# A seventh weight slot in the first two jobs of a streaming-encoder block

### Which function is being tuned?

```python
def _swiglu(h, w_in, w_out):
    gate, up = jnp.split(h @ w_in, 2, axis=-1)
    return (jax.nn.silu(gate) * up) @ w_out

mod = (c_act @ w_cond[layer] + b_cond[layer])[:, None, :]  # (B,1,9D)
sh1, sc1, gt1, sh2, sc2, gt2, sh3, sc3, gt3 = jnp.split(mod, N_MOD, axis=-1)
# macaron half-step FFN 1
h = _rmsnorm(x, norm_pre[layer, 0]) * (1.0 + sc1) + sh1
y = _swiglu(h, ffn_w_in[layer, 0], ffn_w_out[layer, 0])
x = x + FFN_RES_WEIGHT * gt1 * _rmsnorm(y, norm_post[layer, 0])
# parallel head-group token mixing
...
# macaron half-step FFN 2
...
```

### What does the change do?

The ring of jobs 0 and 1 has seven slots instead of six, visited in the order of `RING7`. The new slot `fw6` lies over the first half of landing buffer 1; the prologue's cast of chunk 2 goes there and waits until VectorE's count is 8. Seven casts instead of six are issued in the prologue, and each later cast in job 0 waits for the chunk seven before it. The reloads of job 1 follow the same ring, seven chunks behind. The last five slots that jobs 2 and on take over are those of the same chunks as before.

```diff
+RING7 = (3, 4, 6, 0, 1, 5, 2)
...
-        d_fw = [Land(sem("fw%d" % i)) for i in range(6)]
-        d_fp = [Land(sem("fp%d" % i)) for i in range(6)]
-        d_wb = [Land(sem("wb%d" % i)) for i in range(6)]
+        d_fw = [Land(sem("fw%d" % i)) for i in range(7)]
+        d_fp = [Land(sem("fp%d" % i)) for i in range(7)]
+        d_wb = [Land(sem("wb%d" % i)) for i in range(7)]
...
         fw.append(at("fw5", [128, 2048], BF16, R + 45056))
+        fw.append(at("fw6", [128, 2048], BF16, R + 32768))
...
-        WB = {c: d_wb[c % 6].next() for c in range(NCHUNK)}
+        WB = {c: d_wb[c % 7].next() for c in range(NCHUNK)}
...
-                    slot = ("fw", p % (6 if j < 2 else 5))
+                    slot = ("fw", RING7[p % 7] if j < 2 else p % 5)
...
             def cast(c):
 
                 t, land, _ = FW[0, c]
-                if c < 6:
-                    k = (5, 6, 7, 7, 7, 7)[c]
+                if c < 7:
+                    k = (5, 6, 7, 7, 7, 7, 7)[c]
                     G_.wait_ge(d_stg[k].h, 16)
-                    if c == 5:
-                        G_.wait_ge(s_acc, 16)
+                    if c in (2, 5):
+                        G_.wait_ge(s_acc, {2: 8, 5: 16}[c])
                 else:
-                    free, value = released(0, c - 6)
+                    free, value = released(0, c - 7)
                     G_.wait_ge(free, value)
-                    G_.wait_ge(WB[c - 6][0], WB[c - 6][1])
+                    G_.wait_ge(WB[c - 7][0], WB[c - 7][1])
                 G_.dma_start(out=t[:, 0:width(c)], in_=wf_d[0, c, :, 0:width(c)]).then_inc(land, 16)
...
-            for c in range(6):
+            for c in range(7):
                 cast(c)
...
-                    if j == 0 and f + 6 < NCHUNK:
-                        cast(f + 6)
+                    if j == 0 and f + 7 < NCHUNK:
+                        cast(f + 7)
...
-                    if j == 0 and i == 1 and NF + 6 * nn + ci + 6 < NCHUNK:
-                        cast(NF + 6 * nn + ci + 6)
+                    if j == 0 and i == 1 and NF + 6 * nn + ci + 7 < NCHUNK:
+                        cast(NF + 6 * nn + ci + 7)
```

### What did one profiled run look like?

The page is one execution under the profiler, slowest core; times in us unless marked ns, Lnnn a source line. Parts: engine busy times, 40 slices in busy tenths (PEclk is TensorE's granted clock), DMA queues, the critical chain, the costliest instruction groups (busy, mean ns, idle before and its releaser), DMA issues.

```text
span 2513.0 us, 41549 instructions; the slowest of 8 cores (2480.7 to 2513.0 us)
## 1 busy us (share of the span) xinstructions
PE 2438.2 (97%) x13057; PEld 1169.3 (47%) x13314; DVE 1389.2 (55%) x2535; ACT 926.5 (37%) x1649; POOL 206.2 (8%) x292
## 2 busy tenths in 40 slices
PE   4999999999899999999999999999999999999998
PEld 2444444444444444444444444444444444444444
DVE  5752446545278377287386386386486475434243
ACT  2311221222444545445445445444444434222221
POOL 1001100000010110111101100100101001000000
PEclk9999889999999999999999999999999999999999
DMA  9999768869799889889889756666655755865653
GB/s 264 231 254 242 221 144 223 228 169 302 217 235 247 226 208 254 231 199 268 227 207 257 218 188 209 210 194 211 217 200 189 228 166 176 278 216 189 218 192 122
DMA packets 136306, 545.20 MB, mean 217 GB/s; under 512 B 16416, under 2 KB 18720, under 8 KB 123552
## 3 DMA queue, kind: packets, MB, share of 16 engines
q1 hardware_dynamic: 120688, 440.20, 54.7%
q0 software_dynamic: 6192, 43.00, 12.7%
q10 hardware_dynamic: 9216, 59.33, 7.7%
HBM read 516.78 MB, written 94.37 MB: 243 GB/s over the span
## 4 chain that ended last, share of the span: by engine, by line
PE 87%; DMA 7%; DVE 2%; issue 2%; ACT 0%; SPq 0%; DVEq 0%; POOL 0%; ACTq 0%; POOLq 0%
PE psum_all L598 22%; PE psum_all L558 21%; PE psum_all L574 21%; PE psum_all L627 4%; PE psum_all L724 4%; PE psum_all L620 4%; DMA wf_s<-fw 3%; PE psum_all L636 2%; DMA fw<-w_ffn 2%; PE psum_all L504 2%; DMA stg<-w_cond 1%; PE psum_all L638 1%; DVE Sf L1291 1%; DMA fw<-wf_s 1%; PE psum_all L612 1%
## 5 line engine op out<-in xcount | busy, mean ns | idle before, releaser
L598 PE MATMUL psum_all<-fw,act 128*128 128x512 bf16 x2252 | 539.8, 387 | 17.0 <-DMA fw<-w_ffn 5.0
L558 PE MATMUL psum_all<-hF,fw 128*128 128x512 bf16 x2240 | 543.8, 384 | 4.3 <-issue 1.3
L574 PE MATMUL psum_all<-hF,fw 128*128 128x512 bf16 x2234 | 543.7, 384 | 3.8 <-issue 1.3
L906 ACT ACTIVATE tg<-psum_all 128x512 f32<-128x512 f32 x352 | 209.9, 596 | 712.6 <-PE psum_all L558 695.3
L1174 DVE SCALAR_TENSOR_TENSOR tg<-tg,psum_all 128x512 f32<-128x512 f32 x352 | 240.7, 684 | 288.4 <-ACT tg L906 285.7
L598 PEld LDWEIGHTS psum_all<-fw,act 128*128 128x128 bf16 x2288 | 222.4, 99 | 284.4 <-issue 67.9
L558 PEld LDWEIGHTS psum_all<-hF,fw 128*128 128x128 bf16 x2288 | 220.5, 99 | 261.0 <-issue 34.9
L574 PEld LDWEIGHTS psum_all<-hF,fw 128*128 128x128 bf16 x2288 | 220.0, 99 | 260.3 <-issue 33.1
L1180 DVE SCALAR_TENSOR_TENSOR act<-tg,psum_all 128x512 bf16<-128x512 f32 x352 | 241.0, 685 | 81.2 <-PE psum_all L574 75.2
L1191 DVE TENSOR_TENSOR ob<-psum_all,G 128x512 f32<-128x512 f32 x112 | 74.8, 686 | 144.0 <-ACT tg L913 143.1
L913 ACT ACTIVATE tg<-psum_all 128x512 f32<-128x512 f32 x128 | 75.8, 599 | 197.0 <-PE psum_all L598 180.2
(11 more groups left out here) (162 smaller groups left out, 2389.2 us busy)
## 6 DMA issues: line engine op xcount, KB each, us to landing
fw<-wf_s SPq DMA_DIRECT2D x320, 512.0 KB, 6.9
mw<-wm_s ACTq DMA_DIRECT2D x53, 1024.0 KB, 9.7
fwe<-wf_s SPq DMA_DIRECT2D x96, 512.0 KB, 4.4
stg<-w_cond SPq DMA_DIRECT2D x36, 1024.0 KB, 15.7
xre<-x SPq DMA_DIRECT2D x40, 512.0 KB, 12.4
wf_s<-w_ffn POOLq DMA_DIRECT2D x17, 1024.0 KB, 15.3
fw<-w_ffn POOLq DMA_DIRECT2D x32, 512.0 KB, 13.9
wf_s<-fw SPq DMA_DIRECT2D x32, 512.0 KB, 20.4
```

What stands on the lines that cost most here:

```text
L558: mt = P.matmul(bank(b), lhsT=w3[:, kk, 0:128], rhs=h[:, kk, :], start=(kk == 0), stop=(kk == 7))
L574: mt = P.matmul(bank(b + 1), lhsT=w3[:, kk, 128:256], rhs=h[:, kk, :], start=(kk == 0), stop=(kk == 7))
L598: mt = P.matmul(bank(tt), lhsT=acts[i][:, f, tt * 128:(tt + 1) * 128], rhs=wt[:, (f - f0) * 512:(f - f0 + 1) * 512], start=(f == 0), stop= ...
L906: A.activation(out=tg[(gi - 1) % 2][:], in_=bank(2 * (p % 2)), func=AF.Tanh, scale=0.5).then_inc(s_tanh, 1)
```

### What were the times without the change?

| | before |
|---|---|
| time, median of 3 runs | 2490.54 us (2488.97 to 2529.09) |
| time of the profiled execution | 2514.03 us |
| its span (core 6, the slowest) | 2513.0 us |
| span of core 4 in the same execution | 2480.7 us |
| PE busy on core 6 | 2438.2 us (97%) |
| ACT / DVE / POOL busy | 926.5 / 1389.2 / 206.2 us |
| HBM traffic over the span | 243 GB/s |
| cast of a chunk, issue to landing, median | 13.9 us |
| write back of a chunk, issue to landing, median | 20.4 us |

### What happened to the run time?

About level: a run takes 0.2% less time than it did.

| | before | changed |
|---|---|---|
| time, median of 20 runs | 2490.72 us | 2485.76 us |
| lowest | 2488.37 us | 2483.18 us |
| ratio | | 0.998, 95% interval 0.9973 to 0.9987 |
| time of the profiled execution | 2514.03 us | 2483.35 us |
| its span, slowest core | 2513.0 us | 2482.3 us |

The kernel became 5.0 us faster, by the interval 3 to 7 us. The two profiled executions can't be subtracted as they stand: in that of before, cores 6 and 7 ran from 230 to about 390 us at a granted clock of 0.81 and ended 30 us behind the rest. The other six cores ended at about 2482 us before, as a mean, and the eight cores at 2479 us after.

A forecast was written before the change was run, and what follows sets the result against it. TensorE was taken to bound the kernel where the change acts, with one late weight near 223 us; 3.0 us counted of 2.4 to 5.0 us fewer waits gave 2490.5 - 3.0 = 2487.5 us, range 2480 to 2493 us.

The forecast's parts named there:

- What bounds the kernel: Job 0 before 220 us: TensorE is the bound, busy 38 to 39 of each 40 us, casts and write backs behind it.
- one late weight near 223 us: Output phase of job 0: TensorE waits for a cast, 5.0 us on core 6 and 2.4 us on core 4.
- the early seventh cast: Moves from after 60 us, DMA share 0.85 and some 6 us of DMA time unused, into the prologue.
- a chunk step sooner: Later casts of job 0: asked for about 7 us sooner, more than the 5.0 us the late one missed by.
- The sum: Whole kernel: 2.4 to 5.0 us fewer waits, 3.0 us counted, so 2490.5 - 3.0 = 2487.5 us.
- The wait that goes away: TensorE's wait for a cast near 223 us: 2.4 to 5.0 us fewer, of which 3.0 us was counted.
- The clock: Granted clock, 0.82 after 220 us on core 6: not touched by intent, no gain counted.
- The new wait on VectorE's count: Prologue, chunk 2's cast: should cost nothing, as that cast waits for the last landing buffer anyhow.
- The way to the other side: Full prologue: seventh cast, 1 MB at 248 GB/s, delays a weight or x tile 4 us; 2494 us, no separate chance given.
- The sums of the conditioning vectors: Their 8.2 us were to stay as they are.

### Why was the prediction right in its direction and short in its size?

**What bounds the kernel, right.** TensorE was said to bound job 0, with one late weight near 223 us in the output phase. In the traces of before it waits 2.4 to 5.0 us for casts there on the eight cores, 3.7 us as a mean; in the changed kernel no core waits for a cast between 64 and 320 us. The main cause of the 5.0 us is that this wait is gone, and with it a stretch at half clock behind it that cost some 1.3 us as a mean of the cores. With job 0's part of the change alone the ratio was 0.9981 (interval 0.9971 to 0.9992) and the mean span of the eight cores 5.0 us shorter, with job 1's part alone the ratio was 1.0003 (0.9993 to 1.0013).

**How the slot does it, half right.** The prediction named two things: the DMA engines lost some 6 us between 60 and 100 us, which the early seventh cast would use, and later casts are asked for a chunk step sooner. It took the second as the cure, and argued by one cast: 7 us sooner is more than the 5.0 us by which that cast missed. That argument fails. With the seventh slot given to the late chunk alone, it was asked for some 12 us sooner than with job 0 as before, yet the mean wait on casts was 5.8 us, against 5.6 us with job 0 as before on that chip, and the mean span of the cores 2488.4 us, against 2488.5 us for the kernel before. The wait had spread over neighbouring chunks.

The runs show two ways to the gain, and each alone gives most of it. The first is the lost transfer time. Before, all six slots were full and written back by about 71 us, TensorE freed the first at 73 us, and the DMA engines stood at a share of 0.17 from 70 to 75 us on core 4; from 85 to 200 us they were full on every core, so the time lost there wasn't made up before TensorE waited, 150 us later. With six slots, no cast asked for sooner, and only two 1 MB loads of conditioning weights moved ahead of that hole, the ratio was 0.9983 on one chip and 0.9984 on another, the mean span fell by 3.7 and 3.8 us, and on the second chip the mean wait on casts was 0.6 us, against 4.2 us in the kernel before. The second is the longer distance between casts and their use, for all chunks and not for one. With seven slots but the seventh cast held until chunk 0 was released, so that the share from 60 to 100 us stayed at 0.88 (0.85 before), the ratio was 0.9983 (0.9971 to 0.9995), the mean span again fell by 3.7 us, and 2.0 us of waits on casts remained, against 3.2 us with the hole filled on that chip. With both, the waits were zero and the mean span fell by 4.7 us. So the two overlap, neither is shown to be the larger, and the change has both. The prologue's cast without the longer distance isn't enough: it moved the hole to 75 to 80 us and gave a ratio of 0.9994 (0.9984 to 1.0005). Which of the job's transfers give way when the casts come one chunk sooner was not separated.

The Trainium skill, in "Trainium Kernel Development and Optimization", section "Key Constraints", says that DMAs issued from the SP, ACT and POOL queues all run on the same 16 DMA engines and interleave. The traces agree: two loads on the SyncE queue, moved to before 75 us, took 3.6 us from TensorE's waits for casts that GpSimd's queue issues.

**The size, short.** The sum counted 3.0 us of a span of 2.4 to 5.0 us; 5.0 us was measured (interval 3 to 7 us), so the forecast sits at the near edge of the interval. Two terms of the sum were off. The wait that goes away was set too low: its rows were two cores of one execution and 3.0 us lies near the lower of them, while the mean of the eight cores was 3.7 us in that trace. The clock was put at nothing, as a thing that the change doesn't touch. It does: behind the wait, on six of eight cores of before, TensorE ran at a granted clock of 0.50 and lost 1.2 to 2.7 us by it, 1.3 us as a mean of the eight, and in the changed kernel on none. The two make 3.7 + 1.3 = 5.0 us, an estimate from the traces, which meets the measured median in part by luck. On a chip where the unchanged kernel and the one with the hole filled were both traced, the same two terms fell by 3.6 and 1.1 us and the mean span of the cores by 5.0 us. In the first pair of traces the cores that kept the clock came down by some 3 us only (2482 to 2479 us). There waits elsewhere took some of it back: from 64 to 320 us TensorE waited 1.1 us more for VectorE, and from 320 to 640 us 0.7 us more for reloads.

**The new wait on VectorE's count, right.** It should cost nothing. On core 4 the first two casts went out at 32.2 and 34.6 us before and at 32.3 and 34.9 us after, and the rest in one go from 37.8 and 38.5 us; in both kernels what released them was the landing of the conditioning weights, and not the count.

**The way to the other side, not taken.** The seventh cast was feared to hold up a tile in the full prologue by 4 us. Up to 64 us the waits of TensorE came to 33.0 us before and 33.4 us after as means of the cores, 0.4 us.

**The sums of the conditioning vectors, right.** The wait for the second of them is 8.1 us before and 8.1 us after as a mean.

### What carries over to other kernels?

A stretch in which the DMA engines stand still while the compute engine is busy looks free. If the engines are full from there until the next late tile, it can come back as a wait, here 150 us later; so look for the last hole ahead of a saturated stretch, not only at the tile that was late. Any transfer that must be done anyway can fill it, and moving two loads in the issue order did nearly as much (3.7 and 3.8 us) as a slot of 4 KB a partition. Freeing only the late tile in a saturated stretch moves the wait to its neighbours; compare the sum of the waits over all cores, not the one row. And when a wait of TensorE is priced, look at the granted clock right behind it: here a mean wait of 3.7 us carried some 1.3 us more.

### What did the runs show of the hardware?

- After the waits for a cast of 2.4 to 5.0 us near 220 us, TensorE was at a granted clock of 0.50 (1.2 of 2.4 GHz) on six of eight cores, for an estimated cost of 1.2 to 1.7 us on five and 2.7 us on one; it had run at 1.00 up to the wait. Cores 3 and 4, with 4.1 us in two pieces and 2.4 us, stayed at 1.00, and so did a core of the unchanged kernel on another chip with 6.1 us in three pieces. With waits of at most 1.7 us (six slots, two loads moved ahead) no core fell.
- The same job 0 waited for casts 3.7, 4.2 and 5.6 us as means of eight cores on three chips, one execution each, and the kernel with two loads moved ahead 3.2 and 0.6 us on two. A difference of 2 us between kernels in such a wait says little unless both were traced on the same chip, and more than once.
- A write back of 512 KB took 26.6 us in the full stretch at 182 us and as little as 7.2 us (core 3 of the unchanged kernel on another chip, of the five issued from 60 to 86 us) near the hole. So the wait for a slot's write back says as much of how full the engines are as of the slot.
